# Two moves of issue order in a two-layer encoder kernel: the opening expert slabs against two held slabs, and the memory norm against the key projection

**Profile.** How to read it: one execution, slowest core, us unless ns; L and a number is a source line. 1 busy time by engine, 2 the same in 40 slices (tenths; PEclk the granted TensorE clock), 3 DMA queues, 4 the chain that set the end, 5 groups by cost and what they waited for, 6 DMA issues and landing times.

```text
span 1706.4 us, 23441 instructions
## 1 busy us (share of the span) xinstructions
PE 1662.5 (97%) x8722; PEld 1421.3 (83%) x8722; DVE 1292.8 (76%) x1099; ACT 1044.7 (61%) x943; POOL 21.0 (1%) x32
## 2 busy tenths in 40 slices
PE   5999999999999998999999999999999999999996
PEld 4897899999887787788888888888888888888885
DVE  6773656555467764698888988988988988988986
ACT  5351445444356553577777777777777777777774
POOL 1000000000000100000000000000000000000000
PEclk9996999999999999999999999999999999999998
DMA  9651545655653443699999999999979999999993
GB/s 317 197 174 46 188 131 157 195 176 194 197 174 126 136 159 133 225 362 377 323 366 380 328 378 366 329 371 371 328 282 366 325 377 349 344 372 348 362 366 121
DMA packets 222436, 461.46 MB, mean 270 GB/s; under 512 B 7314, under 2 KB 52580, under 8 KB 222388
## 3 DMA queue, kind: packets, MB, share of 16 engines
q1 hardware_dynamic: 221696, 459.53, 75.6%
q0 software_dynamic: 528, 1.22, 0.2%
q10 hardware_dynamic: 164, 0.04, 0.0%
HBM read 459.72 MB, written 1.05 MB: 270 GB/s over the span
## 4 chain that ended last, share of the span: by engine, by line
issue 60%; PE 35%; DVE 3%; ACT 1%; DMA 1%; POOL 0%; ACTq 0%; DVEq 0%; SPq 0%; POOLq 0%
PE ps L1595 14%; PE ps L1561 6%; PE ps L1581 6%; PE ps L1785 4%; PE ps L1671 1%; PE ps L1717 1%; PE ps L1697 1%; DVE w_lo L372 1%; PE ps L1661 1%; ACT w_hi L368 1%; DMA raw<-in_moe_w_gate 1%; PE ps L1811 0%; DMA rows<-in_ev_conv_w 0%; DVE a_lo L917 0%; DVE u L1073 0%
## 5 line engine op out<-in xcount | busy, mean ns | idle before, releaser
L372 DVE TENSOR_TENSOR w_lo<-raw,w_hi 128x2048 fp32r<-128x2048 f32 x431 | 981.3, 2290 | 239.5 <-ACT w_hi L368 238.7
L368 ACT ACTIVATE w_hi<-raw 128x2048 fp32r<-128x2048 f32 x431 | 825.8, 1919 | 341.8 <-PE ps L2007 123.4
L2007 PE MATMUL ps<-w_hi,e_hi 128*128 128x512 f32 x896 | 354.9, 396 | 2.4 <-DVE w_lo L372 1.3
L2007 PE MATMUL ps<-w_hi,e_lo 128*128 128x512 f32 x896 | 349.6, 390 | 0.0
L2007 PE MATMUL ps<-w_lo,e_hi 128*128 128x512 f32 x896 | 349.0, 390 | 0.0
L2007 PEld LDWEIGHTS ps<-w_hi,e_hi 128*128 128x128 f32 x896 | 168.3, 188 | 37.5 <-DVE w_lo L372 3.2
L2007 PEld LDWEIGHTS ps<-w_hi,e_lo 128*128 128x128 f32 x896 | 168.1, 188 | 36.0
L2007 PEld LDWEIGHTS ps<-w_lo,e_hi 128*128 128x128 f32 x896 | 168.4, 188 | 33.3
L2029 PE MATMUL ps<-w_hi,at_hi 128*128 128x512 f32 x448 | 175.1, 391 | 1.9 <-DVE at_lo L1444 1.9
L2029 PE MATMUL ps<-w_hi,at_lo 128*128 128x512 f32 x448 | 174.4, 389 | 0.0
L2029 PE MATMUL ps<-w_lo,at_hi 128*128 128x512 f32 x448 | 174.3, 389 | 0.0
(11 more groups left out here) (299 smaller groups left out, 1871.2 us busy)
## 6 DMA issues: line engine op xcount, KB each, us to landing
raw<-in_moe_w_up SPq DMA_DIRECT2D x112, 1024.0 KB, 7.2
raw<-in_moe_w_gate SPq DMA_DIRECT2D x110, 1024.0 KB, 7.2
raw<-in_moe_w_down SPq DMA_DIRECT2D x110, 1024.0 KB, 6.6
raw<-in_xa_wkv SPq DMA_DIRECT2D x16, 1024.0 KB, 5.2
raw<-in_ev_w_in SPq DMA_DIRECT2D x14, 1024.0 KB, 8.6
raw<-in_od_w_in SPq DMA_DIRECT2D x12, 1024.0 KB, 5.1
raw<-in_ffd_w_gate SPq DMA_DIRECT2D x11, 1024.0 KB, 5.3
raw<-in_ffd_w_up SPq DMA_DIRECT2D x11, 1024.0 KB, 5.4
```

The source lines that it names most:

```text
L368: nc.scalar.activation(w_hi[:, n % CUT, :], at_, ACT.Copy).then_inc(hi_cut, 1)
L372: nc.vector.tensor_tensor(w_lo[:, n % CUT, :], place(n, r, behind)[0], w_hi[:, n % CUT, :].bitcast(F32), ALU.subtract).then_inc(lo_cut, 1)
L2007: mm = T.matmul(ps[:, bank, :], s, m, start=(h == 0 and k == 0 and j == 0), stop=(h == 1 and k == 3 and j == 2))
```

**Timings so far.**

| what | value |
|---|---|
| time, median of 3 | 1707.51 us (1706.68 to 1708.7) |
| the profiled execution's own time, its span | 1708.24 us, 1706.4 us |
| PE busy, share of the span | 1662.5 us, 97% |
| DVE busy, ACT busy | 1292.8 us (76%), 1044.7 us (61%) |
| HBM read | 459.72 MB, 270 GB/s over the span |
| expert gate and up products (L2007, first of three matmuls): busy, idle before | 354.9 us, 2.4 us |
| transfers in slices 18 to 40 of 40 (experts) | busy nearly throughout |

**Reference program.**

```python
mem_n = rms_norm(mem, mem_norm_g)                    # 256 memory tokens, used by both cross-attentions
# layer 0, even mixer: the input projection gives q, k, v, g (512 columns each) and three conv groups
gb, gc, hc, q, k, v, g = split_cols(rms_norm(x, mix_norm_g[0]) @ w_in, EVEN_SPLITS)
q = rotary(to_heads(q), positions); k = rotary(to_heads(k), positions)
...
# layer 1, after differential attention:
x = x + memory_cross_attention(rms_norm(x, xa_norm_g[1]), mem_n, wq, wkv, wo)
t = rms_norm(x, ffn_norm_g[1])
top_v, top_i = lax.top_k(t @ router_w, 2)            # 2 of 8 experts per token
out = sum(gates[:, e:e+1] * ((silu(t @ w_gate[e]) * (t @ w_up[e])) @ w_down[e]) for e in range(8))
```

**Modification.** SyncE issues the four opening slabs of expert 0 ahead of the wait on `xs_o` and of the two held slabs; the rest of expert 0 follows them, and the loop over experts starts at 1. At the start, TensorE computes the key projection before it transposes the memory; ScalarE cuts two more slabs before it squares the memory, into a scratch of its own; VectorE rotates the queries and cuts those two slabs before it norms the memory, and rotates the keys before it forms the memory's low part.

```diff
@@ -449,9 +449,12 @@
                 blocks_in(q, e, 1, NB, behind)
                 last_in(q, e, behind)
 
+            opening_in(0, 0, False)
             sp.wait_ge(xs_o, 2 * XH)
             gate_in(HP, HP, HB + 1, False)
-            with sp.Fori(0, HP) as q:
+            blocks_in(0, 0, 1, NB, False)
+            last_in(0, 0, False)
+            with sp.Fori(1, HP) as q:
                 expert(q, q, False)
             opening_in(HP, HP, False)
             blocks_in(HP, HP, 1, HB, False)
@@ -530,11 +533,11 @@
             act.dma_start(rows[ROWS["conv"]:N_ROWS, :],
                           ev_conv_w[0].rearrange("j (k p) -> (j k) p", p=P)).then_inc(in_row, 16)
 
-            def squares(name, src):
+            def squares(name, src, into=rot[:, :, :].rearrange("p a n -> p (a n)")):
 
                 k = 2 * [n for n in NORMS if n != "ret"].index(name)
                 for t in range(2):
-                    nc.scalar.activation(rot[:, :, :].rearrange("p a n -> p (a n)"), src[:, t, :], ACT.Square,
+                    nc.scalar.activation(into, src[:, t, :], ACT.Square,
                                          accum_out=sums[:, t:t + 1]).then_inc(n_sq, 1)
                     act.wait_ge(n_sq, k + t + 1)
 
@@ -568,10 +571,10 @@
             nc.scalar.activation(sin[:, :, :], ang[:, :, :], ACT.Sin).then_inc(setup_s, 1)
             nc.scalar.activation(cos[:, :, :], ang[:, :, :], ACT.Sin, scale=0.5).then_inc(setup_s, 1)
             stage("evq", 2)
+            stage("evk", 2)
             act.wait_ge(in_mem, 16)
-            squares("mem", tbt)
+            squares("mem", tbt, u[:, 8192:9216])
             turn_hi("mem", m_hi)
-            stage("evk", 2)
             stage("evv", 2)
             act.wait_ge(in_misc, 8 * 16)
             nc.scalar.activation(decay[:, :, :], decay[:, :, :], ACT.Exp).then_inc(setup_s, 1)
@@ -993,12 +996,14 @@
                 ins.then_inc(acc_free, 2)
 
             stage("evq", 2)
-            norm("mem", tbt, tbt)
-            turn_lo("mem", m_hi, m_lo)
             dve.wait_ge(slab_used, FIRST["evk"])
             rotate(acc("evq", 0, 2), ev_qr, RH, 32, 0, rotated)
             dve.wait_ge(acc_free, BANKS["evk"])
-            stage("evk", 2, {1: lambda: rotate(acc("evk", 0, 2), ev_kr, RH, 32, 0, rotated)})
+            stage("evk", 2)
+            norm("mem", tbt, tbt)
+            dve.wait_ge(slab_used, FIRST["evk"] + 2)
+            rotate(acc("evk", 0, 2), ev_kr, RH, 32, 0, rotated)
+            turn_lo("mem", m_hi, m_lo)
             stage("evv", 2, {1: lambda: freed(V.tensor_copy(ev_v, acc("evv", 0, 2)), 2)})
             dve.wait_ge(setup_s, 3)
             link(V.tensor_scalar(decay[:, :, :], decay[:, :, :], -1.0, None, ALU.mult))
@@ -1636,8 +1641,8 @@
             pe.wait_ge(setup_v, 3)
             turn("x0", tat, 1)
             gemm_t("evq", 1, a_hi, a_lo, TURNS["x0"][0])
+            gemm_t("evk", 1, a_hi, a_lo)
             turn("mem", tbt, 2)
-            gemm_t("evk", 1, a_hi, a_lo)
             gemm_t("evv", 1, a_hi, a_lo)
             gemm_t("evg", 1, a_hi, a_lo)
             gemm_f("evc", 6, a_hi, a_lo)
```

**Forecast.** TensorE, busy 97% of the span, was taken to bound the kernel. About 6.6 us before the experts plus net 3.2 us at the start gave 9.8 us, 9.5 kept: 1698.0 us, range 1695.5 to 1701.5.

**Outcome.** The edit saved 0.58% of the run time.

| | before | after |
|---|---|---|
| median time, 5 runs each | 1707.51 us | 1697.27 us |
| range | 1706.46 to 1708.7 us | 1696.74 to 1699.34 us |
| span of the profiled execution | 1706.4 us | 1695.4 us |

The kernel after is faster: ratio 0.9942, 95% interval 0.9928 to 0.9955. The difference of the medians is 10.24 us.

The account below looks back on a forecast made before the run.

Parts of the forecast that it names:

- Main cause, opening slabs: Before the experts: issuing the four opening slabs ahead removes TensorE's 5.14 us idle before the residual's transposes.
- The clock behind that idle time: After the idle before the experts: TensorE's clock at 0.70 of full over 5 us vanishes too, worth 1.5 us.
- The start: Before the memory's transposes: 3.09 us idle and about 1.5 us low clock become some 1.4 us gap, net 3.2 us.
- the four terms named for the way to the norm: After the query projection: key slab wait 5.4, cut 1.9, squares 2.3, root and scaling 2.2 us; about 12.3 us claimed.
- Both gains reach the end: Router and experts follow in the same order, TensorE nearly never idle, so 9.8 us should reach the end.
- The rival: Transfer-set experts absorb both gains, later norm adds 1.5 us: about 1709 us; chance within 0.2% 0.05, slower 0.02.
- The 0.3 us that the forecast kept back: Whole kernel: of the 9.8 us gain expected to reach the end, only 9.5 us was counted.

**Why the prediction came out, and where it did not fit.**

The change makes the kernel 10.24 us faster by the medians (1707.51 to 1697.27 us, ratio 0.9942, interval 0.9928 to 0.9955). The forecast was 1698.0 us, 9.5 us faster. The main cause is in the SyncE queue: the loads with which the first expert opens no longer stand behind 2 MB of slabs that are held for the fifth expert. The stretch around it became 6.85 us shorter.

**Main cause, opening slabs: as forecast.** The forecast said that TensorE's 5.14 us of idle before the residual's transposes come from a VectorE update standing behind the cut of the first opening slab, whose transfer stood behind the held slabs. With the opening slabs alone moved ahead, and the start left as it was, the kernel took 1700.17 us against 1708.04 before, and the stretch from SyncE's wait for the second cross-attention's values to the second half of the residual update went from 21.43 to 14.58 us. With the opening slabs left behind that wait but put ahead of the held slabs, the stretch was 14.58 us too and the time 1700.24 us. So the cause is the order in the queue, and not that the issue waited for the cross-attention.

**The clock behind that idle time: right in kind, and near in size.** The forecast took 1.5 us from one window of 5 us at 0.70. The next window stood at 0.96, which makes it 1.7 us, and 5.14 + 1.7 = 6.84 us stands beside the 6.85 us by which the stretch shortened. That the two agree to 0.01 us is luck: with the idle time filled by 40 dummy transposes the slab came as late as before, the clock stayed at 1.00 and the stretch lost 1.4 us. So the clock was worth 1.4 to 1.7 us. The whole kernel's time moved by less than its interval in that run (ratio 0.9993, 0.9984 to 1.0002), so this term is shown in the trace and not in the time.

**The start: the sum fits the trace it came from; that this trace stands for all is the step that failed.** The forecast was that 3.09 us of idle ahead of the memory's transposes and about 1.5 us of low clock behind it shrink to a gap of some 1.4 us at the full clock, net 3.2 us. Between the two traces the gap went to 1.29 us, the clock stayed at 1.00, and the start became 3.4 us shorter (47.30 to 43.89). The gap came out of a slip: the four terms named for the way to the norm, 5.4, 1.9, 2.3 and 2.2 us, add to 11.8 us and not to the 12.3 us that the forecast went on with. In the trace of the kernel after they are 5.7, 1.8, 2.3 and 2.5 us, together 12.3, so the total was right by luck and two of its terms were too small.

But "TensorE is idle for 3.09 us" held in one execution. In the three traces of other kernels with the same start (the opening slabs alone moved, the held slabs put last, the idle time filled), TensorE waited only 1.3 us for the norm, and the start took 45.69 to 46.06 us. In all three the query projection began at the low clock (its first matmuls took 0.63 us instead of 0.40). The norm comes from ScalarE and VectorE, which came to it at most 0.4 us later there, so the slow query projection cost next to nothing, and no fall of the clock followed. The start of the kernel after is 1.8 to 2.2 us shorter than these, but that sets a fast query projection against a slow one, and the slow ones took 1.8 to 2.2 us longer. An estimate from these numbers: where the query projection is slow in both orders, either has one gap of about 1.3 us, and the move of the norm is worth next to nothing; no trace here shows the new order with a slow start. With the norm moved alone the kernel took 1705.36 us against 1708.04, 2.7 us less (ratio 0.9986, 0.9977 to 0.9995), in between. How often each start occurs in the timed runs stays open.

**Both gains reach the end: as forecast.** From the second half of the residual update to the end it takes 1018.73 us before and 1018.80 after. The rival, that the experts are set by their transfers and take the gains back as waits, falls: the idle time ahead of the gate and up products is 2.4 us in both. The 0.3 us that the forecast kept back were not lost.

The Trainium skill, in "TensorE: Matmul & The Clock Gate", section "What's actually happening", says that the half clock is the default and activity lifts it, and that how much of a kernel's beginning runs at it differs from run to run. The traces agree that it differs, and that it is lifted while TensorE works: at the start the same instructions took 0.40 us a matmul in one execution, and in another 0.63 us for the first eight or so and 0.40 after them.

**What to carry to other kernels.**

Read what stands ahead of a late transfer in its own queue before blaming the wait in front of it: here 2 MB that were first needed in the fifth expert delayed the slab that TensorE's next step hung on, and swapping them was worth 6.85 us. Price an idle gap of TensorE with the clock behind it, here 5.14 us of wait and 1.4 to 1.7 us of half clock, and count only that part of the half clock in which TensorE works. A gap read from one trace may be another gap in the next execution; where the clock is in play, look at a second trace of the same code before taking its length as the gain.

**What the runs showed of the hardware that was not expected.**

- The same 1.86 us of idle in the last expert block left the clock at 1.00 in five of the six traces and was followed by 4 us at 0.57 to 0.58 in the sixth (the idle time before the experts filled with dummy transposes). There VectorE's wait for the last results was 8.56 us instead of the 6.96 us with the held slabs moved last: 1.6 us from the clock alone, for the same code.
- The granted-clock column said 1.00 for the start (18 to 22 us) of the execution whose matmuls took 0.63 us there instead of 0.40. At the start of a trace the durations tell the clock better than the column.
- A TensorE that begins slow can make the start shorter: in the order of before it took 45.69 us with a slow query projection and 47.30 us with a fast one. The fast one ran into 3.09 us of idle instead of 1.3, and into a fall of the clock that cost 1.7 us.
